# Reordering the weight transfers of an RG-LRU and HGRN2 block, with the second column pair split on chip

## The diff under test

- GpSimd issues its transfers in a new explicit order, and ScalarE writes the negatives in that order: in each turn of the loop the next X (or V, F) pair's after the gates, then that of the quarter of the turn after next, then that of the next gates, ahead of the conv copies and the factor steps.
- Pair 1 does not go through GpSimd: SyncE reads it in two halves into a new buffer `raw1`, ScalarE copies each half to `hi[1]`, VectorE subtracts.
- Pair 0 is laid out on the host piece by piece, so each piece is one run per partition.
- The third X product goes to the PSUM tile `mix[1]`, and the second scaled tile to `TH` (the two further early buffers).
- The square sums are computed within the third X product, no longer before the last step of the first two.
- 16 warm-up products for 10; x tiles 1 and 3 are loaded on ScalarE's queue; the order of SyncE's loads and of VectorE's early steps is changed.

```diff
-ENTRIES = [("X", 0), ("X", 1), ("G", 0), ("q", 0), ("X", 2), ("q", 1), ("G", 1), ("X", 3), ("q", 2), ("G", 2),
-           ("V", 0), ("q", 3), ("G", 3)] + PAIRS[9:]
+
+
+ENTRIES = [("X", 0), ("X", 1), ("G", 0), ("q", 0), ("X", 2), ("q", 1), ("X", 3), ("q", 2), ("G", 1), ("V", 0), ("q", 3),
+           ("G", 2), ("F", 0), ("q", 4), ("G", 3), ("q", 5), ("V", 1), ("F", 1), ("q", 6), ("V", 2), ("q", 7),
+           ("F", 2), ("q", 8), ("F", 3), ("q", 9), ("V", 3), ("q", 10), ("q", 11)]
 ENTRY = {nj: e for e, nj in enumerate(ENTRIES)}
-WARM = 10
+RAW = 2
+WARM = 16
+
 
...
             return t_[:].rearrange("p (c t) -> p c t", t=w)
 
-        def pair_view(t_):
-            return t_[:].rearrange("p (s k c) -> p s k c", s=2, k=KD)
+        def piece_view(t_, i):
+
+            k = PIECES[i]
+            return t_[:, 2 * P * k.start:2 * P * k.stop].rearrange("p (s k c) -> p s k c", s=2, c=P)
+
+        def xs(i):
+
+            return TH if i == 1 else XS
+
+        def product(g):
+
+            return mix[1] if g == 2 else prod[g % 2]
 
...
                 def load_piece(i):
-                    w = pairs[0].rearrange("p (s k c) -> p s k c", s=2, k=KD)
-                    sp.dma_start(pair_view(raw)[:, :, PIECES[i]], w[:, :, PIECES[i]]).then_inc(piece_landed[i], 16)
+                    k = PIECES[i]
+                    cs = slice(2 * P * k.start, 2 * P * k.stop)
+                    sp.dma_start(raw[:, cs], pairs[0][:, cs]).then_inc(piece_landed[i], 16)
+
+                def load_half(s):
+                    cs = slice(s * D, (s + 1) * D)
+                    sp.dma_start(raw1[:, cs], pairs[1][:, cs]).then_inc(half_landed[s], 16)
+
+                def load_x(k):
+                    sp.dma_start(stage[k][:], xT[k]).then_inc(x_landed[k], 16)
 
                 load_piece(0)
                 for h in range(2):
                     cs = slice(h * HALF, (h + 1) * HALF)
                     sp.dma_start(stage[0][:, cs], xT[0][:, cs]).then_inc((x_landed[0], x_late_landed)[h], 16)
-                for k in range(1, KD):
-                    sp.dma_start(stage[k][:], xT[k]).then_inc(x_landed[k], 16)
-                    if k < len(PIECES):
-                        load_piece(k)
-                    if k == 3:
-                        sp.dma_start(par[:], par_d).then_inc(params_landed, 16)
-                        sp.dma_start(fresh[:], fresh_d).then_inc(params_landed, 16)
+                load_piece(1)
+                load_x(2)
+                load_piece(2)
+                load_x(4)
+                load_x(5)
+                load_half(0)
+                load_x(6)
+                load_x(7)
+                sp.dma_start(par[:], par_d).then_inc(params_landed, 16)
+                sp.dma_start(fresh[:], fresh_d).then_inc(params_landed, 16)
+                load_half(1)
 
...
                 def low_part(e):
 
                     name, j = ENTRIES[e]
-                    pool.wait_ge(minus_high, e)
+                    pool.wait_ge(minus_high, e - RAW + 1)
                     to = gwl if name == "G" else lo[SLOT[PAIR[name, j]]]
                     pool.dma_start(to[:], source(e), accum_op=ALU.add).then_inc(landed(e, True)[0], 16)
 
-                def parts(e):
-                    if e + 1 < len(ENTRIES):
-                        high_part(e + 1)
-                    low_part(e)
+                def high(name, j):
+                    high_part(ENTRY[name, j])
+
+                def low(name, j):
+                    low_part(ENTRY[name, j])
 
...
                 pool.wait_ge(x_landed[KD - 2], 16)
-                high_part(1)
-                parts(1)
-                parts(2)
-                parts(3)
+                high("G", 0)
+                high("q", 0)
+                low("G", 0)
+                low("q", 0)
+                high("X", 2)
+                high("q", 1)
                 lru_constants()
-                for e in range(4, ENTRY["F", 1]):
-                    parts(e)
+                low("X", 2)
+                low("q", 1)
+
+                high("X", 3)
+                high("q", 2)
+                low("X", 3)
+                high("G", 1)
+                low("q", 2)
+                low("G", 1)
+
+                high("V", 0)
+                high("q", 3)
+                low("V", 0)
+                high("G", 2)
+                low("q", 3)
+                low("G", 2)
+
+                high("F", 0)
+                high("q", 4)
+                low("F", 0)
+                high("G", 3)
+                low("q", 4)
+                low("G", 3)
+
+                high("q", 5)
+                high("V", 1)
+                low("q", 5)
+                low("V", 1)
+
+                high("F", 1)
+                high("q", 6)
+                low("F", 1)
+                low("q", 6)
...
+                high("V", 2)
+                high("q", 7)
+                low("V", 2)
+                low("q", 7)
+                high("F", 2)
+                high("q", 8)
+                low("F", 2)
+                low("q", 8)
+                high("F", 3)
+                high("q", 9)
+                low("F", 3)
+                low("q", 9)
+                high("V", 3)
+                high("q", 10)
+                low("V", 3)
+                high("q", 11)
+                low("q", 10)
+                low("q", 11)
...
+                for k in (1, 3):
+                    act.dma_start(stage[k][:], xT[k]).then_inc(x_landed[k], 16)
                 table(LOG_EXP)
 
                 def high_piece(i):
                     act.wait_ge(piece_landed[i], 16)
-                    A(hi[0][:, :, PIECES[i]], pair_view(raw)[:, :, PIECES[i]], ACT.Copy).then_inc(piece_high, 1)
+                    A(hi[0][:, :, PIECES[i]], piece_view(raw, i), ACT.Copy).then_inc(piece_high, 1)
+
+                def high_half(i):
+                    act.wait_ge(half_landed[i], 16)
+                    A(hi[1][:, i], raw1[:, i * D:(i + 1) * D].rearrange("p (k c) -> p k c", c=P),
+                      ACT.Copy).then_inc(half_high, 1)
 
...
+                    if k == 5:
+                        high_half(0)
+                high_half(1)
 
...
 
+                minus_part("G", 0)
...
                 first_tap(0)
-                minus_part()
+                first_tap(1)
+                minus_part("q", 0)
                 conv_high(0)
-                first_tap(1)
                 conv_high(1)
-                minus_part()
-                minus_part()
+                minus_part("X", 2)
                 first_tap(2)
+                minus_part("q", 1)
 
                 for b in range(NB):
                     last = b == NB - 1
-                    if b:
-                        minus_part()
                     table(SIGMOID)
                     lru_gates(2 * b)
                     if not last:
                         first_tap(2 * b + 3)
                     lru_gates(2 * b + 1)
+                    if not last:
+                        minus_part(*(("X", 3), ("V", 0), ("F", 0))[b])
                     table(LOG_EXP)
                     lru_decay(2 * b)
                     lru_decay(2 * b + 1)
                     if not last:
+                        minus_part("q", b + 2)
+                        minus_part("G", b + 1)
                         conv_high(2 * b + 2)
                         conv_high(2 * b + 3)
-                        minus_part()
+                    else:
+                        minus_part("q", 5)
                     lru_factor(2 * b)
                     lru_factor(2 * b + 1)
-                    if not last:
-                        minus_part()
                     if b < NB - 2:
                         first_tap(2 * b + 4)
-                    if b == NB - 2:
-                        minus_part()
+                    if last:
+                        minus_part("V", 1)
                 for p in range(NB):
                     table(SIGMOID)
                     if p in (1, 2):
-                        minus_part()
-                        minus_part()
+                        minus_part(*(None, ("V", 2), ("F", 3))[p])
                     if p == 2:
                         gate_sigmoid(1)
                     forget_gate(2 * p)
                     if p == 0:
-                        minus_part()
                         gate_sigmoid(0)
+                    if p in (1, 2):
+                        minus_part("q", (None, 7, 9)[p])
                     table(LOG_EXP)
                     log_f(2 * p)
-                    if p == 3:
-                        minus_part()
                     hist_decay(2 * p)
                     table(SIGMOID)
                     forget_gate(2 * p + 1)
                     if p == 0:
                         act.wait_ge(gate_transposed, 1)
                         A(QO[:], mix[0][:], ACT.Copy).then_inc(queries_ready, 1)
-                    else:
-                        minus_part()
                     keys_by_token(2 * p)
```

(99 more changed lines are left out.)

## The computation

```python
u = rmsnorm(h, pre_norm_w[layer])
p = jnp.einsum('bsd,de->bse', u, w_in[layer])
lru_x, lru_gate, q, f_raw, v, hgrn_gate = jnp.split(p, split_at, axis=-1)
xc = causal_depthwise_conv(lru_x, conv_w[layer], conv_b[layer])
y_lru = rg_lru(xc, lru_w_a[layer], lru_b_a[layer], lru_w_x[layer], lru_b_x[layer],
               lru_lambda[layer]) * jax.nn.silu(lru_gate)
lb = lower_bounds[layer]
f = lb + (1.0 - lb) * jax.nn.sigmoid(f_raw.astype(f32))
o = hgrn2_chunked(heads(jax.nn.silu(q.astype(f32))), heads(1.0 - f),
                  heads(v.astype(f32)), heads(jnp.log(f)))
o = rmsnorm(o, hgrn_gnorm_w[layer].reshape(HGRN_HEADS, HGRN_DV)).reshape(bsz, seq, D_HGRN)
y_hgrn = (o * jax.nn.silu(hgrn_gate.astype(f32))).astype(dt)
y = jnp.einsum('bsm,md->bsd', jnp.concatenate([y_lru.astype(dt), y_hgrn], axis=-1), w_out[layer])
h = h + rmsnorm(y, post_norm_w[layer]).astype(dt)
```

## The kernel as it stood

| what | value |
|---|---|
| time, median of 3 runs | 467.89 us (466.06 to 468.65) |
| the profiled execution | 466.62 us, span of its slowest core 464.9 us |
| spans of the 8 cores | 451.2 to 464.9 us |
| TensorE busy | 422.3 us, 91% of the span |
| ScalarE, VectorE, GpSimd busy | 246.1, 236.7, 71.8 us |
| one 1 MB weight transfer, issue to landing, median | high 9.9 us, low 9.8 us |
| low part of the gates (512 KB), issue to landing, median | 9.1 us |
| GpSimd's queue | 52.43 MB, 46.2% of the 16 DMA engines' span |
| one turn of the loop (low gate transfers issued at 97.53 and 135.34 us) | 37.8 us |

### Profiler output for the unedited kernel

How to read it: one execution, slowest core, us unless ns; L and a number is a source line. 1 busy time by engine, 2 the same in 40 slices (tenths; PEclk the granted TensorE clock), 3 DMA queues, 4 the chain that set the end, 5 groups by cost and what they waited for, 6 DMA issues and landing times.

```text
span 464.9 us, 5727 instructions; the slowest of 8 cores (451.2 to 464.9 us)
## 1 busy us (share of the span) xinstructions
PE 422.3 (91%) x2436; PEld 371.3 (80%) x2436; DVE 236.7 (51%) x251; ACT 246.1 (53%) x224; POOL 71.8 (15%) x104
## 2 busy tenths in 40 slices
PE   4987999998998938999799799999999999996995
PEld 4864888886887938988699778999888999894684
DVE  1696843684675673128604104411253144899952
ACT  3874525946974983278555115640257374658121
POOL 1011170010020020100105100101001110008700
PEclk9798999999999987999989989999999999999799
DMA  6948457189169239580604991582917958916001
GB/s 142 304 147 196 129 94 170 47 197 209 47 135 242 76 75 262 111 231 1 178 4 82 257 262 35 148 215 70 265 28 184 269 110 252 324 57 254 1 0 45
DMA packets 11497, 68.05 MB, mean 146 GB/s; under 512 B 1616, under 2 KB 2128, under 8 KB 5072
## 3 DMA queue, kind: packets, MB, share of 16 engines
q0 software_dynamic: 7776, 52.43, 46.2%
q1 hardware_dynamic: 3552, 15.25, 9.8%
q10 hardware_dynamic: 144, 0.00, 0.0%
HBM read 67.16 MB, written 0.52 MB: 146 GB/s over the span
## 4 chain that ended last, share of the span: by engine, by line
PE 53%; DMA 15%; ACT 13%; issue 10%; DVE 5%; SPq 2%; POOL 1%; DVEq 0%; ACTq 0%; POOLq 0%
PE prod L1181 20%; PE prod L1191 10%; PE mix L1233 10%; DMA lo<-pairs 7%; PE mix L1191 5%; DMA gwl<-gates 4%; PE prod L1373 4%; DMA XC<-xT 3%; ACT lo L455 2%; ACT R L485 2%; DMA hi<-pairs 2%; ACT L440 1%; DVE SB L829 1%; ACT xch L468 1%; ACT mix L487 1%
## 5 line engine op out<-in xcount | busy, mean ns | idle before, releaser
L1181 PE MATMUL prod<-xh,hi 128*128 128x512 f32 x224 | 89.0, 397 | 6.3 <-DMA lo<-pairs 6.3
L1181 PE MATMUL prod<-xl,hi 128*128 128x512 f32 x224 | 88.5, 395 | 0.0
L1181 PE MATMUL prod<-xh,lo 128*128 128x512 f32 x224 | 88.4, 394 | 0.0
L1191 PE MATMUL prod<-hi,xh 128*128 128x256 f32 x256 | 74.0, 289 | 2.6 <-DMA lo<-pairs 2.6
L1191 PE MATMUL prod<-hi,xl 128*128 128x256 f32 x256 | 73.1, 286 | 0.0
L1191 PE MATMUL prod<-lo,xh 128*128 128x256 f32 x256 | 73.1, 286 | 0.0
L455 ACT ACTIVATE lo<-hi 128x2048 fp32r<-128x2048 f32 x23 | 43.8, 1908 | 49.5 <-DMA hi<-pairs 49.4
L1181 PEld LDWEIGHTS prod<-xh,hi 128*128 128x128 f32 x224 | 42.7, 191 | 15.8 <-DMA lo<-pairs 3.6
L1191 PEld LDWEIGHTS prod<-hi,xh 128*128 128x128 f32 x256 | 49.8, 195 | 2.9 <-issue 2.8
L1181 PEld LDWEIGHTS prod<-xh,lo 128*128 128x128 f32 x224 | 42.9, 191 | 9.1
L1181 PEld LDWEIGHTS prod<-xl,hi 128*128 128x128 f32 x224 | 42.9, 191 | 8.8
(11 more groups left out here) (218 smaller groups left out, 780.6 us busy)
## 6 DMA issues: line engine op xcount, KB each, us to landing
hi<-pairs POOLq DMA_DIRECT2D x23, 1024.0 KB, 9.9
lo<-pairs POOLq DMA_DIRECT2D x23, 1024.0 KB, 9.8
WO<-w_out SPq DMA_DIRECT2D x4, 2048.0 KB, 9.6
gwh<-gates POOLq DMA_DIRECT2D x4, 512.0 KB, 3.7
gwl<-gates POOLq DMA_DIRECT2D x4, 512.0 KB, 9.1
XC<-xT SPq DMA_DIRECT2D x3, 512.0 KB, 11.8
I<-xT SPq DMA_DIRECT2D x2, 512.0 KB, 10.4
raw<-pairs SPq DMA_DIRECT2D x2, 256.0 KB, 8.5
```

The costliest lines, as they stand in the source:

```text
L1181: ins = M(prod[g % 2][:, half * HALF:(half + 1) * HALF], w[:, i % 2, k], u[:, half, k], start=(first and k == 0), stop=(last and k == KD - 1))
L1191: ins = M(out_, u[:, c // 4, k, t], w[:, :, k], start=(first and k == 0), stop=(last and k == KD - 1))
```

## Measured

Change in run time: +3.8%.

The changed kernel took 485.86 us (median of 4 runs, 483.37 to 491.24), the kernel before beside it 467.22 us (466.06 to 468.65). The ratio is 1.038, with a 95% interval of 1.0324 to 1.0435: slower by nearly 4%, and far outside the forecast range. In some executions of most kernels the cores of one half of the chip show a lower granted clock and the time is some per cent longer (491.24 us here); the medians take such runs in, the ratios leave them out.

A forecast was written before the change was run, and what follows sets the result against it. Up to the tail TensorE, busy 422.3 of 464.9 us, was taken to set the time. From 467.9 us, less 24.3 of waits and 3.5 of clock, plus 5 of new waits: 445 us, 8 in 10 between 438 and 454.

The forecast's parts named there:

- The waits named will go, 24.3 us: TensorE's waits on the slowest core for square sums and low parts of pairs, fourth quarter and gates: nearly all 24.3 us go.
- The gate copy gains 6 us by standing ahead of two conv copies and four factor steps, and its low part then lands in time: On ScalarE in the loop: the copy comes about 6 us earlier, more than the 2.0 us the gates were late.
- The new order on GpSimd only bunches transfers: In each turn low parts of a quarter and of the gates are bunched; counted within the 5 us for new waits.
- New waits cost 5 us: Allowance of 5 us for first-quarter and third-pair low parts landing close to need, and for bunched low parts in each turn.
- The early low parts of the first quarter and the third pair land within 1 or 2 us of need: Their transfers of 9 us leave only that margin; counted within the 5 us allowed for new waits.
- The clock gives back 3.5 us: Fewer TensorE gaps raise the granted clock: half of 5.2 us around the 9.3 us gap, 1 us for gaps before it.
- Slower only if low parts come a transfer late in every turn, 480 us: Bunched low parts, behind GpSimd's constants on one queue, give four waits of 9 us: 480 us; chance of slower 0.02.

## Review

### Why the prediction was wrong

The main cause of the slower kernel: ScalarE's copies that negate a high part were moved to the wrong side of work that TensorE's next products depend on. In the loop they stand ahead of the LRU factor steps, and each of turns 1 and 2 grew by 6.5 us or more; the copy of the last quarter (a "quarter" is the product of one query or gate column pair, which VectorE reads out of PSUM) stands at the end of ScalarE's last pass, and TensorE waited 14.7 us for its low part. With the loop's copies put behind the factor steps, and GpSimd's transfers ordered to match, the kernel took 462.53 us instead of 485.86 us. With only the last quarter's copy put back before the keys-by-token copy it took 467.51 us. With both, and the first tap of turn 0 ahead of a copy that waits for its transfer, it took 442.68 us, against 466.57 us of the kernel before.

Step by step:

- *The waits named will go, 24.3 us.* Right for these waits. TensorE's waits for the square sums, for the second pair, for two gate blocks, for the fourth quarter and for two more pairs leave 0.2 us on core 5.
- *The gate copy gains 6 us by standing ahead of two conv copies and four factor steps, and its low part then lands in time.* The low parts did land in time, but this is the step that failed. It put down a gain and nothing for the work that is delayed: it asked what the copy gains and not what waits behind it. The factor steps are part of a ring: gate products, ScalarE's sigmoids to factor steps, VectorE's scans and taps, VectorE's read of the quarter, next gate product. In the kernel before, that read was done at 108.4 us in turn 1. TensorE had begun the first gate product of the turn at 107.0 us, after 2.0 us of waiting for the transfer, and the one that needs the read follows 2.7 us later (the sigmoids of the two stand at 110.09 and 112.81 us), at about 109.8 us. So the ring was only some 1.4 us behind the transfer, and of the 2.0 us wait no more than that could be had without shortening the ring. Three copies and a wait, less the copy that stood there already, made ScalarE's part 5.8 us longer, and turns grew from 37.8 and 37.5 us to 44.3 and 44.2: by 4.4 us for the ring, and by some 1.8 us because the gate matmuls behind the wait of 6.6 us ran at a mean granted clock of 0.81 (10.3 us for 8.45). The Trainium skill, in "PSUM — Partial Sum Buffer", section "Engine vs sequencer instructions", says that the queues of ScalarE, VectorE and GpSimd are strictly first in, first out; the trace agrees: ScalarE stood 2.98 us at the gate copy while the factor steps behind it had their inputs.
- *The new order on GpSimd only bunches transfers.* Partly wrong. In the new order GpSimd waits for ScalarE's copy of a pair before it issues the gates' high part: at 86.0 us for 80.7 before, and it took 9.6 us to land, for 3.7. ScalarE then waited for it within the ring. With that one transfer issued ahead of the pair's low part the turns fell to 40.9 us and the time to 474.45 us.
- *New waits cost 5 us.* They were 33.4 us, and of another kind than was named. Of the feared late low parts one came, in none of the four turns: the last quarter's copy had gone to the end of the last ScalarE pass, and TensorE waited 14.7 us for its low part. Of this 9.2 us is the copy's place; the transfer, issued 0.1 us ahead of a 2 MB transfer of `w_out`, also took 15.5 us, and 8.4 us with the copy put back. The prediction names no wait behind the loop's end.
- *The early low parts of the first quarter and the third pair land within 1 or 2 us of need.* They cost no wait. What cost time in turn 0 was the third pair's high part: ScalarE stood 6.95 us for it, with the tap behind it that VectorE needed, and TensorE waited 5.0 us for VectorE.
- *The clock gives back 3.5 us.* On core 5 it gained from 160 to 200 us (0.96 for 0.87) and lost from 60 to 160 us (0.92 for 1.00), where the read waits now lie. Of the 3.5 us, 1 us was put on gaps before 160 us, though the kernel before had 1.00 from 60 to 160 us already, with waits of 2.0 and 1.7 us in it. With all three places mended the 140 us from 60 to 200 stand at 1.00.
- *Slower only if low parts come a transfer late in every turn, 480 us.* The measured 485.86 us is near this by luck, for the mechanism was another: gate products waited for a low part on one core of eight, for 0.2 us.

The sum's 445 us stands near the 442.68 us of the kernel with all three places mended, but does not describe it: there the gate copy stands behind the factor steps, not ahead of them. What is shown is that the waits named could go without as many new ones: on core 5 of that kernel TensorE's waits are 16.8 us, for 37.1 before, and the span is 27.4 us shorter.

The medians moved by some 4 us more than the spans of core 5, by 18.4 us against 14.2 for the last quarter's copy and by 23.3 against 19.1 for the loop's copies, because the time goes by the slowest core. In the profile of after that was core 7, at a granted clock of 0.898; in the profiles of the mended kernels no core was under 0.95. Open is why cores 6 and 7 ran at that clock. They stand at 0.90 to 0.92 in single executions of the kernels that keep read waits in turns 1 and 2 too (with the last quarter's copy alone put back, and with the gates' high transfer alone), and in none of the five with the loop's copies put back; whether the waits bring it about was not tried.

### What to carry to other kernels

When work on an engine that executes in order is moved earlier, count both what it releases and what it delays, and look for a ring through the work behind it: a wait for a transfer can hide a ring that is only 1.4 us shorter, as here. A wait that goes is worth only the distance to the next thing that ends. Go through a reordered list to its last entry: here TensorE waited 14.7 us on account of one misplaced copy near the end, against 24.3 us of waits that the new order had freed.

### What was not expected of the hardware

A high transfer of the gates (512 KB) took a median of 3.7 us before and 9.5 us after, where it was issued 0.6 us behind a 1 MB low transfer, which itself takes a median of 8.9 us. Issued ahead of that low transfer again, with all else as after, it took 4.1 us.

The last low transfer (1 MB) took 15.5 us with a 2 MB transfer issued 0.1 us behind it, and 8.4 us where none was issued until it had landed; one pair of traces, and the overlap was not varied alone.

A wait of 2.0 us did not lower TensorE's granted clock (1.00 in the 5 us behind it); behind a wait of 6.6 us the first 3.3 us of matmuls had 0.50, 1.2 GHz.

A turn of the loop took the same 35.54 us in turns 1 and 2 of both kernels that had no read wait there, so it is TensorE's own time at full clock.
